# Layer norm steps spread over the output half, two banks for retention outputs, and later column sums in a two-layer trunk

## What was changed

The layer norm blocks of a convolution section were all done beside the 16 tiles that open the next section; nine are now done there and five in the output projection. Retention outputs go to bank 5 or 7 by turns, turned outputs to bank 3, and the norm transposes that used bank 7 in a retention section to a tile bank. Retention scores are made at the end of the step before. Column sums are made two blocks behind the convolution instead of one, with three buffers instead of two. The first residual step stands ahead of the first convolution block. GpSimd's weight casts by DMA are issued three in the second retention section and four in the first convolution section instead of all in the former, and the stores of the convolution taps are issued at an earlier tile.

```diff
@@ -28,6 +28,7 @@
 SCALE = 128.0 ** -0.5
 GROW = 2080
 NWS = 3
+LN_TILES = (3, 5, 7, 8, 9, 10, 11, 13, 15)
 OUT_ROWS = (12, 13, 14, 15, 0, 1, 2, 3, 4, 5, 6, 7, 8, 9, 10, 11)
@@ -163,22 +164,28 @@
     else:
         k = before[1]
         e.ln_stats(k)
-        first, each = (3, 1) if n == 16 else (2, 2)
-        j = 0
-        for i in range(n):
-            tile(i)
-            if i == first:
-                e.ln_std(k)
-            if i >= first:
-                for _ in range(each):
+        if n == 16:
+            j = 0
+            for i in range(n):
+                tile(i)
+                if i == 3:
+                    e.ln_std(k)
+                if i in LN_TILES:
                     e.ln_block(k, j)
                     j += 1
-        while j < 14:
-            e.ln_block(k, j)
-            j += 1
-
-
-def out_proj(e, before, tile):
+        else:
+            for i in range(n):
+                tile(i)
+                if i == 2:
+                    e.ln_std(k)
+                if i >= 2:
+                    e.ln_block(k, 2 * i - 4)
+                    e.ln_block(k, 2 * i - 3)
+            e.ln_block(k, 12)
+            e.ln_block(k, 13)
+
+
+def out_proj(e, before, last, tile):
 
     if before is None:
         for j in range(4):
@@ -192,10 +199,22 @@
     e.residual_load(L, k, 0)
     e.residual_load(L, k, 1)
     e.residual_load(L, k, 2)
+    rest = iter(range(len(LN_TILES), 14) if L == 1 and k < last else ())
+
+    def norm_block():
+        j = next(rest, None)
+        if j is not None:
+            e.ln_block(k, j)
+
+    norm_block()
     e.out_half(L, k, 0, 0)
+    norm_block()
+    norm_block()
     if L == 1:
         tile(0)
+        norm_block()
         tile(1)
+        norm_block()
     e.out_half(L, k, 0, 1)
     e.out_scale(L, k, 0)
     for i in range(2 * L, 4):
@@ -215,7 +234,7 @@
 
     head_tiles(e, before, first, 16)
     e.ret_keys(16 * k)
-    out_proj(e, before, lambda j: e.feature(0, k, j))
+    out_proj(e, before, k, lambda j: e.feature(0, k, j))
     gates = iter(range(4, 20))
 
     def gate():
@@ -226,7 +245,8 @@
     for s in range(16):
         hp, c = s // 4, s % 4
         r = 16 * k + s
-        e.ret_scores(r)
+        if s == 0:
+            e.ret_scores(r)
         if s < 15:
             e.ret_keys(r + 1)
         if 4 <= s < 12:
@@ -248,6 +268,7 @@
             e.ret_out(r)
             if s:
                 e.ret_turn(r - 1)
+            e.ret_scores(r + 1)
         if 4 <= s < 12:
             e.mem_exp(0, k, s - 4)
             if s % 2:
@@ -298,7 +319,7 @@
             e.glu_store(k, 3)
             e.glu_load(k, 2)
 
-    out_proj(e, before, second)
+    out_proj(e, before, 0, second)
     gates = iter(range(4, 20))
 
     def gate(n):
@@ -314,11 +335,13 @@
             e.mem_exp(1, k, 2 * cb)
         if cb:
             e.conv_cast(k, cb - 1)
+        if cb == 0 and before is not None:
+            e.residual(before[0], before[1], 0)
         e.conv(k, cb)
         if cb == 0:
             e.mem_scores(1, k, 0)
             e.mem_exp(1, k, 0)
-        if before is not None and cb < 4:
+        if before is not None and 1 <= cb < 4:
             if cb == 1:
                 e.residual_load(before[0], before[1], 3)
             e.residual(before[0], before[1], cb)
@@ -330,8 +353,8 @@
             e.glu_load(k, cb + 3)
         if cb < 4:
             e.mem_scores(1, k, 2 * cb + 1)
-        if cb:
-            e.ln_sum(k, cb - 1)
+        if cb >= 2:
+            e.ln_sum(k, cb - 2)
         if after is not None and 5 <= cb < 9:
             e.norm_load(after[0], after[1], cb - 5)
         if cb < 8:
@@ -356,6 +379,7 @@
             e.rope(after[1])
         if after is not None and 7 <= cb < 11:
             e.norm_turn(after[0], after[1], cb - 7)
+    e.ln_sum(k, 10)
     e.conv_cast(k, 11)
     if after is not None:
         e.mem_values(1, k)
@@ -498,8 +522,8 @@
         t1b = [g32[:, 1024 * i:1024 * i + 512] for i in range(2)]
         t2b = [g32[:, 1024 * i + 512:1024 * i + 1024] for i in range(2)]
         CWb = [sb(f"CW{i}", [128, 4, 8, 32], BF16) for i in range(3)]
-        ybb = [sb(f"yb{i}", [128, T], BF16) for i in range(2)]
-        ysqb = [sb(f"ysq{i}", [128, T], BF16) for i in range(2)]
+        ybb = [sb(f"yb{i}", [128, T], BF16) for i in range(3)]
+        ysqb = [sb(f"ysq{i}", [128, T], BF16) for i in range(3)]
         zb = [sb(f"z{i}", [128, T], F32) for i in range(2)]
         ab = [sb(f"ab{i}", [128, T], BF16) for i in range(2)]
         MEAN = sb("MEAN", [128, T], F32)
@@ -817,7 +841,7 @@
 
                     def norm_turn(self, L, k, c):
                         t.wait_ge(s_hb, N.at("hb", (L, k, c)))
-                        b = 7
+                        b = 7 if (L, k) in ((1, ng), (2, 0)) or L == 0 and k != 1 else tile_bank()
                         fill(("tr", L, k, c), b)
                         turned(b, hb[c % 2], 8).then_inc(s_full[b], 1)
@@ -913,12 +937,12 @@
                             fill(("lm", k), 5)
                             fill(("lq", k), 6)
                         t.wait_ge(s_yb, N.at("yb", (k, cb)))
-                        t.matmul(bank(5), lhsT=ones[:], rhs=ybb[cb % 2][:], start=(cb == 0), stop=(cb == 11)
+                        t.matmul(bank(5), lhsT=ones[:], rhs=ybb[cb % 3][:], start=(cb == 0), stop=(cb == 11)
                                  ).then_inc(s_full[5] if cb == 11 else s_ls, 1)
                         if cb < 11:
                             N.up("ls", (k, cb, 0))
                         t.wait_ge(*empty(("cv", k, cb)))
-                        t.matmul(bank(6), lhsT=ones[:], rhs=ysqb[cb % 2][:], start=(cb == 0), stop=(cb == 11)
+                        t.matmul(bank(6), lhsT=ones[:], rhs=ysqb[cb % 3][:], start=(cb == 0), stop=(cb == 11)
                                  ).then_inc(s_full[6] if cb == 11 else s_ls, 1)
                         if cb < 11:
                             N.up("ls", (k, cb, 1))
@@ -974,15 +998,15 @@
                         t.wait_ge(*empty(("v", k, hp, c)))
                         if not first:
                             t.wait_ge(s_stbf, N.at("stbf", r - 1 if c else r - 13))
-                        fill(("o", r), 5)
+                        fill(("o", r), 5 + r % 2 * 2)
                         for h in range(2):
-                            o = bank(5)[:, h * DV:(h + 1) * DV]
+                            o = bank(5 + r % 2 * 2)[:, h * DV:(h + 1) * DV]
                             ins = t.matmul(o, lhsT=ST[r % 2][:, h, :], rhs=v[:, c, h * DV:(h + 1) * DV],
                                            start=True, stop=first)
                             if not first:
                                 ins = t.matmul(o, lhsT=q[:, h, :], rhs=state_bf[:, 2 * hp + h, :],
                                                start=False, stop=True)
-                        ins.then_inc(s_full[5], 1)
+                        ins.then_inc(s_full[5 + r % 2 * 2], 1)
                         fill(("d", r), 6)
                         for h in range(2):
                             ins = t.matmul(bank(6)[:, h * DV:(h + 1) * DV],
@@ -992,8 +1016,8 @@
 
                     def ret_turn(self, r):
                         t.wait_ge(*empty(("o", r)))
-                        fill(("tn", r), 7)
-                        turned(7, ON[r % 2], 3).then_inc(s_full[7], 1)
+                        fill(("tn", r), 3)
+                        turned(3, ON[r % 2], 3).then_inc(s_full[3], 1)
 
                     def out_half(self, L, k, nb, h):
                         w = ("out", L, k, nb, h)
@@ -1124,11 +1148,11 @@
 
                     def conv_cast(self, k, cb):
                         v.wait_ge(s_conv, N.at("conv", (k, cb)))
-                        if cb >= 2:
-                            v.wait_ge(s_ls, N.at("ls", (k, cb - 2, 0)))
+                        if cb >= 3:
+                            v.wait_ge(s_ls, N.at("ls", (k, cb - 3, 0)))
                         elif k:
                             v.wait_ge(*full(("lm", k - 1)))
-                        v.tensor_copy(out=ybb[cb % 2][:], in_=convT[:, cb, :]).then_inc(s_yb, 1)
+                        v.tensor_copy(out=ybb[cb % 3][:], in_=convT[:, cb, :]).then_inc(s_yb, 1)
                         N.up("yb", (k, cb))
 
                     def ln_stats(self, k):
@@ -1204,7 +1228,7 @@
                     def ret_out(self, r):
                         k, hp, c = r // 16, r % 16 // 4, r % 4
                         first = k % ngs == 0 and c == 0
-                        o2 = bank(5)[:, 0:2 * DV].rearrange("p (h v) -> p h v", h=2)
+                        o2 = bank(5 + r % 2 * 2)[:, 0:2 * DV].rearrange("p (h v) -> p h v", h=2)
                         d2 = bank(6)[:, 0:2 * DV].rearrange("p (h v) -> p h v", h=2)
                         v.wait_ge(*full(("o", r)))
                         for h in range(2):
@@ -1235,8 +1259,8 @@
                         v.wait_ge(*full(("tn", r)))
```

(28 more changed lines are left out.)

## The program it belongs to

```python
# D=1024, SEQ=2048, BATCH=16, MEM_LEN=256, CHUNK=128, branch 1536, memory heads 4x128
for i in range(2):
    h = rmsnorm(x, norm_pre_g[i])
    if i == 0:   # q, k (8 heads x 128, rotated), v (8 x 192), xq, gate from one projection
        branch, xq, gate = retention_branch(h @ ret_w_in, positions)
        # per chunk: scores = (q k^T) * decay mask; o = scores v + q state;
        #            state = state * decay + k^T v; o = layernorm over each head's 192
    else:        # u, g, xq, gate
        branch, xq, gate = conv_branch(h @ conv_w_in, dw_w, dw_b, ln_g, ln_b)
        # glu = u * sigmoid(g); y = causal depthwise conv, width 31; silu(layernorm over 1536)
    xa = memory_attention(xq, mem_k, mem_v)       # softmax over 256 rows
    y = concat([branch, xa]) * silu(gate)
    x = x + rmsnorm(y @ w_out, norm_post_g[i])
```

## The kernel as it stood

| | |
|---|---|
| time, median of 3 | 2847.37 us (2836.51 to 2848.52) |
| the profiled execution | 2839.98 us, span of its slowest core 2838.1 us |
| TensorE matmul, busy | 2341.8 us (83% of the span) |
| VectorE, busy | 1240.2 us (44%) |
| ScalarE, busy | 1296.3 us (46%) |
| GpSimd, busy | 485.1 us (17%) |
| DMA | 526.11 MB, mean 185 GB/s |
| granted TensorE clock, slowest core | 0.944 |

### Profiler output for the unedited kernel

The page is one execution under the profiler, slowest core; times in us unless marked ns, Lnnn a source line. Parts: engine busy times, 40 slices in busy tenths (PEclk is TensorE's granted clock), DMA queues, the critical chain, the costliest instruction groups (busy, mean ns, idle before and its releaser), DMA issues.

```text
span 2838.1 us, 49450 instructions; the slowest of 8 cores (2823.7 to 2838.1 us)
## 1 busy us (share of the span) xinstructions
PE 2341.8 (83%) x14864; PEld 1124.8 (40%) x14864; DVE 1240.2 (44%) x2970; ACT 1296.3 (46%) x2665; POOL 485.1 (17%) x846
## 2 busy tenths in 40 slices
PE   2778766679988888898998898988988888988885
PEld 1344332234443445343443345433443345433332
DVE  3254351316633267236553267335563256333423
ACT  2464352434553447244453447344463446444442
POOL 2343231102310014002220014001220023100000
PEclk9899887899999999999999999999999999999997
DMA  7995898883456544664447644664537644665753
GB/s 210 281 286 175 224 177 221 240 244 123 158 184 199 178 155 151 202 194 153 166 151 225 187 145 164 198 191 151 179 130 223 198 144 165 190 200 165 219 165 104
DMA packets 205518, 526.11 MB, mean 185 GB/s; under 512 B 24272, under 2 KB 121680, under 8 KB 179408
## 3 DMA queue, kind: packets, MB, share of 16 engines
q1 hardware_dynamic: 195936, 514.73, 58.7%
q0 software_dynamic: 7600, 7.41, 2.2%
q10 hardware_dynamic: 1728, 0.83, 0.1%
HBM read 453.55 MB, written 84.08 MB: 189 GB/s over the span
## 4 chain that ended last, share of the span: by engine, by line
PE 36%; DMA 26%; DVE 10%; issue 10%; SPq 9%; ACT 8%; POOL 2%; ACTq 1%; DVEq 0%; POOLq 0%
PE psum L804 19%; DMA glu_s<-stage 13%; PE psum L1014 11%; SPq L1760 4%; DMA WS<-wo_s 3%; DMA convT<-conv_w_in 3%; DMA X<-x 2%; PE psum L907 2%; DMA convT<-ret_w_in 2%; ACT P L1442 1%; PE psum L810 1%; DVE G L1111 1%; DMA X<-xm_s 1%; DMA convT<-ret_w_out 1%; SPq L1763 1%
## 5 line engine op out<-in xcount | busy, mean ns | idle before, releaser
L804 PE MATMUL psum<-hT,WS 128*128 128x512 bf16 x4128 | 1006.0, 394 | 62.5 <-DVE stage L1122 21.2
L804 PEld LDWEIGHTS psum<-hT,WS 128*128 128x128 bf16 x4128 | 400.5, 101 | 575.6 <-issue 181.7
L804 PE MATMUL psum<-WS,hT 128*128 128x512 bf16 (+1 forms) x2080 | 437.2, 362 | 59.9 <-DVE G L1111 33.1
L1014 PE MATMUL psum<-WS,yT 128*128 128x512 bf16 x2048 | 453.9, 382 | 15.5 <-DMA WS<-wo_s 12.0
L1497 POOL TENSOR_TENSOR small<-small,mhalf 128x1 f32<-128x1 f32 x132 | 77.8, 589 | 1417.8 <-DVE small L1257 941.2
L1014 PEld LDWEIGHTS psum<-WS,yT 128*128 128x128 bf16 x2048 | 200.6, 98 | 262.9 <-issue 28.8
L804 PEld LDWEIGHTS psum<-WS,hT 128*128 128x128 bf16 x2080 | 199.5, 99 | 253.4 <-issue 95.4
L1246 DVE TENSOR_TENSOR convT<-psum,gpost 128x512 f32<-128x512 f32 x128 | 88.5, 692 | 457.9 <-ACT junk L1277 457.1
L1520 POOL TENSOR_TENSOR QK<-G 128x512 bf16<-128x512 f32 x128 | 184.2, 1440 | 401.2 <-DVE G L1111 399.9
L1361 ACT ACTIVATE yT<-psum 128x512 bf16<-128x512 f32 x256 | 153.0, 598 | 178.2 <-PE psum L804 177.8
L1122 DVE SCALAR_TENSOR_TENSOR stage<-z,psum 128x512 bf16<-128x512 f32 x96 | 66.0, 688 | 338.0 <-ACT z L1370 334.4
(11 more groups left out here) (97 smaller groups left out, 2863.8 us busy)
## 6 DMA issues: line engine op xcount, KB each, us to landing
WS<-wo_s SPq DMA_DIRECT2D x60, 1024.0 KB, 5.7
WS<-wfm_s SPq DMA_DIRECT2D x52, 1024.0 KB, 8.4
G<-glu_s SPq DMA_DIRECT2D x384, 135.0 KB, 3.9
WS<-wug_s SPq DMA_DIRECT2D x42, 1024.0 KB, 5.9
X<-x SPq DMA_DIRECT2D x64, 512.0 KB, 7.4
X<-xm_s SPq DMA_DIRECT2D x64, 512.0 KB, 6.7
WS<-wqk_s SPq DMA_DIRECT2D x28, 1024.0 KB, 6.0
CW<-cw_s SPq DMA_DIRECT2D x96, 256.0 KB, 4.6
```

The source lines that it names most:

```text
L804: ins = t.matmul(out, lhsT=l, rhs=r, start=(i == 0), stop=(i == len(pairs) - 1))
L1014: ins = t.matmul(bank(b), lhsT=yT[:, OUT_ROWS[8 * h + i], h_cols(c)], rhs=w_tile(w)[:, i, :], start=(h == 0 and i == 0), stop=(h == 1 and ...
```

## On the chip

Run time went down by 0.85%.

The changed kernel took 2820.69 us, the median of 9 runs, beside 2845.48 us of the kernel before in the same comparison. The ratio is 0.9915 with a 95% interval of 0.9887 to 0.9942: faster by 0.9%, where 2.5% was forecast. The profiled execution's slowest core has a span of 2815.3 us. In some executions the cores of one die show a lower granted clock and take longer; ratios and the times of the experiments are of the other executions, and of the run with less work on VectorE and ScalarE, which has no others, cores 0 to 3 alone are read (cores 4 to 7: 0.89 instead of 0.95).

A forecast was written before the change was run, and what follows sets the result against it. The prediction took TensorE as the bound, with only its idle time to win: terms of about 145 us, about half given back, net about 72 of 2847 us, so 2775 us, with a range of 2725 to 2832 us.

The forecast's parts named there:

- the retention terms: Retention loop: a second bank for outputs to win about 30 us, scores made a tile ahead about 25 us.
- The second output bank: Retention outputs: the wait for the normalised copy hides behind the output's own matmuls; about 30 us come back.
- the early scores: Retention loop: scores made a tile ahead shorten the outputs' wait for the masked scores (29.9 us); about 25 us.
- the first term: Retention outputs alternating between two banks: about 30 us of the wait for the normalised copy come back.
- The column sums: Convolution: sums made two blocks behind shorten their wait for the cast (55.0 us); 45 us.
- the layer norm spread: Query/key tiles: spreading layer norm steps shortens the wait for the rotation, which shares VectorE (33.1 us); 20 us.
- the first residual: Ahead of the convolution it frees ScalarE once per section, some 3 us in eight sections; 24 us.
- The memory scores' wait: Wait for the exponential (84.4 us): the first residual ahead of the convolution frees ScalarE, some 3 us per section.
- Half given back, by way of bank 3: About half of 145 us returns: keys wait at bank 3, norm transposes enter tile banks, the next wait shows up.
- The casts counted as nothing: The moved weight casts and the moved stores of the convolution taps were counted as nothing.
- The strongest way to the other side: Bank 3 becomes a chain: 128 chunks each wait 1.5 us more for VectorE, 192 us; time about 2890 us.

## Afterwards

### Why the prediction was right about the sign and wrong about the size

The forecast was 2775 us, 72 us less than before, from 145 us of waits removed of which half would come back. Measured were 25 us less. The sign was right, and the range up to 2832 us held the time; the size failed at the retention terms.

**The second output bank and the early scores (30 and 25 us forecast): the step that failed.** Outputs were to go to two banks by turns, so that TensorE need not wait for the one before to be normalised, and scores were to be made a step early. The forecast added up TensorE's waits in the retention loop (for the normalised copy and for the masked scores) as if each were lost time of its own. Take the retention stretch, from the end of one output projection to the end of the next with a whole retention loop between: it took 139.3 us before and 141.9 us after, in each of six such stretches. The two waits aimed at were 7.9 us a stretch and are gone, but 8.4 us stand in their place, in which the turned outputs wait for ScalarE to copy the keys out of bank 3. Nor was the whole of the first term to be had there. Of the 65.1 us for the normalised copy 30.1 lay in the second retention section (the forecast left 23.5 of them out), as this line of its waits before the change shows (318.5 to 517.2 us, core 3); the six stretches held 4.0 us each, 24 us together.

```profile
PE psum L980 <- ACT ON L1428: 30.1, 5, 23.5
```

With the scores alone moved back to their own step the stretch took 140.3 us, and with one output bank, the turned outputs in bank 7 and the scores still early 141.8 us. So two output banks with a shared bank 3 win nothing, and the early scores cost 1.6 us (with two output banks, against the whole change) to 2.5 us (with one, against the kernel before) in each.

The main cause of the small gain is that the removed waits moved, because VectorE or ScalarE is nearly full in the steps that hold most of them (8.0 of the 11.1 us in one loop before the change): ScalarE was busy for 19.02 of 19.05 us over three steps that also norm the next section's rows, VectorE for 10.95 of 11.50 us over two steps with rotations. With about 4.2 us of work left out on each of the two engines, and no order changed, the stretch fell from 141.9 to 134.9 us (on the four cores that kept their clock): less load is what shortened it. This run does not split how much of the 7.0 us is the load itself and how much the wait for the copied keys, which fell with it from 8.4 to 5.1 us a stretch. And no run gives the turned outputs a bank that nothing else uses: with the scores at their own step, 6.3 us a stretch of that wait come from bank 3 alone, and what the second output bank would win without them stays open.

The whole-span shares of 44% for VectorE and 46% for ScalarE hid this. The Trainium skill (Perfetto Trace Analysis, Optimization Strategy) says that the most-contended engine can change over time and that interleaving such regimes may help; the trace agrees with the first, since ScalarE's 46% of the span is nearly 100% in those three steps, and no run here shows the second.

**Why the early scores lose time.** On TensorE they stand ahead of a tile that could run. They need the next keys' copy, and ScalarE makes it only behind the normalised output of the step before, though the keys were turned earlier. The trace with the whole change shows it; the timeline's columns are start us, us, engine, line, operation, names, shapes, count, and the idle time before it with its releaser.

```profile
1074.37 0.38 PE L834 MATMUL psum<-ident,QK 128*128 128x128 bf16 x4 [0.51 <-DVE yT L1262]
...
1075.78 0.92 ACT L1452 ACTIVATE ON<-psum,small 128x192 bf16<-128x192 f32 x2 [1.16 <-POOL small L1590]
...
1076.59 0.59 ACT L1486 ACTIVATE qkT<-psum 128x512 bf16<-128x512 bf16 x1
...
1077.33 0.33 PE L834 MATMUL psum<-ident,ON 128*128 128x128 bf16 x3 [0.51 <-ACT qkT L1486]
...
1077.62 0.27 PE L989 MATMUL psum<-qkT 128*128 128x128 bf16 x2
1077.72 1.10 PEld L828 LDWEIGHTS psum<-WS,hT 128*128 128x128 bf16 x8
```

The keys are turned by 1074.75 us; their copy (L1486) starts at 1076.59 us, as the normalised output (L1452) ends. The turned output waits for it because it needs bank 3, the scores because they read the copy, and the next tile stands behind both. The Trainium skill (TensorE: Matmul & The Clock Gate, Architectural detail: the array is 16× 32×32, not 1× 128×128) says that ScalarE and VectorE are strictly first in, first out; the trace agrees, as the copy starts only 0.11 us before the recorded end of the operation ahead of it.

**The column sums, the layer norm spread and the first residual (45, 20 and 24 us forecast).** These worked, below their size: with half given back they were to win 44 us. A convolution stretch, cut the same way around a convolution loop, fell from 184.5 to 178.6 us, 29.5 us over five. No run takes the three apart; the traces show where their waits went. The wait of the sums (7.7 us in one such stretch) is gone, but 4.7 us came back as gate tiles waiting for ScalarE, which itself stands idle for rows from memory (15.6 us in that stretch after the change). The sums had waited for the same late engine: in one place before the change they waited 2.77 us for VectorE, which had waited 5.20 us for ScalarE, which had waited 4.81 us for a row. The rotation's wait at the query/key tiles, which share VectorE with the layer norm, fell from 33.1 to 8.9 us over the whole span, but the output projection's wait for the layer norm grew from 1.1 to 18.4 us, which the forecast left out. The memory scores' wait fell by 1.6 us a stretch, not 3.

**Half given back, by way of bank 3.** The bank was the right place, and the direction was wrong. Keys that wait there for the turned product cost 1.3 us a stretch; turned outputs that wait there for ScalarE's copy of the keys cost 8.4 us (6.3 us with the scores at their own step). Another bank was no way out: with the turned outputs moved to the three tile banks the retention stretch grew to 152.0 us. In the retention stretches more than all came back, and in the convolution stretches about half, as forecast there (means of five stretches: 13.1 us of waits gone from each, 7.5 us of others in their place).

**The casts counted as nothing.** Right for the casts: with them alone put back the kernel took 2820.06 us, the same as with the whole change, though 28 to 30 us moved between two neighbouring stretches. No run shows the earlier stores of the taps alone. The two stretches are 13.0 us shorter than before the change even with the casts back, a gain that the forecast did not have and that no run explains.

**The granted clock** plays no part in the retention and convolution stretches: it was 1.00 in the former before and after, and about 0.95 in the latter in both. In the two stretches with the casts it moved with them: 0.93 and 0.87 with the casts spread, 0.87 and 0.90 with all of them in the first.

The strongest way to the other side, a chain through bank 3 that costs 1.5 us a chunk, came at a smaller size: the waits at bank 3 are 9.7 us in a stretch of 16 chunks, 0.6 us a chunk.

### What to carry to other kernels

Before a wait is counted as time to win, look at the engine that ends it, and at the one that feeds that engine, in that stretch: where they were busy for nearly all of it, another buffer or another order moved the wait here, and less work on them shortened the stretch by 7.0 us. Whether work carried to a stretch with room does the same is not shown. Before a step gets a bank that another step uses, ask whose copy empties that bank; here the turned outputs came to wait for the keys' copy. Moving a step earlier on an engine that works in order also moves its operands' waits ahead of everything behind it; here the early scores cost 1.6 to 2.5 us in a stretch of some 140 us. Cutting the trace at landmarks that both kernels share shows gains and losses that the total hides, here 29.5 us won and 15.6 us lost.

### What was not expected of the hardware

Seven weight casts by DMA lengthen whichever of two neighbouring, DMA-heavy stretches they lie in: moving four of the seven took 28 us from one (its DMA share fell from 0.91 to 0.77) and gave 30 us to the other (0.65 to 0.70). TensorE's busy time in a retention stretch rose by about 1.6 us (126.6 to 128.3 us, means over six stretches and the cores) at the same granted clock and the same number of matmuls. Their recorded durations add up to no more than before (254.7 and 254.4 us, means of four cores), so they overlap less: busy time can rise though no matmul became slower.
